# Mixture of experts on 8 cores: experts taken in order of load with less room for the lighter ones, weights and tokens gathered by index

## The edit

The tokens that chose each expert are counted, the experts are ranked by that count, and rank r gets a fixed room of ROOM[r] tokens: 5248 slots in 46 tiles instead of 8192 in 64. Since the expert of a rank is known only at run time, its matrices are fetched by GpSimd with indirect DMAs, 128 rows of 8 KB each. The slot table in DRAM and the scatter are gone; VectorE and TensorE build a list of token numbers by slot with comparisons and small matmuls, and GpSimd gathers tokens by that list, 128 rows of 2 KB a tile. TensorE turns each tile with 8 transposes into one PSUM bank, and VectorE copies it to SBUF; the tiles of rank r + 1 are turned between the gate and up steps of rank r. On the GpSimd queue the gate and up matrices of a rank stand ahead of its token tiles, and its down matrix behind them. Matmuls of gate and up have ROOM[r] columns. The stores of result rows move from GpSimd's to SyncE's queue, the down product cycles over three PSUM banks instead of four, and the shares of the two experts are computed at the start of the expert stage.

```diff
-NSLOT = NEXP * CAP
-NJ = CAP // 128
-OVF_AT = float(CAP)
+ROOM = [512, 448, 448, 384, 384, 352, 320, 320, 288, 288, 288, 256, 256, 256, 224, 224]
+TILES = [(n + 127) // 128 for n in ROOM]
+FIRST = [sum(TILES[:r]) for r in range(NEXP + 1)]
+NT = FIRST[NEXP]
+ROW = [sum(ROOM[:r]) for r in range(NEXP + 1)]
+NO_TILE = 999.0
...
+def slot_tile(t):
+
+    r = max(r for r in range(NEXP) if FIRST[r] <= t)
+    j = t - FIRST[r]
+    return r, j, min(128, ROOM[r] - 128 * j)
...
-    xs_d = nc.dram_tensor("xs_scratch", [NSLOT, 1024], BF16).ap()
+    iota_d = din("iota", [128, 128], BF16)
+    rk_d = din("rk", [128, 354])
     hm_d = nc.dram_tensor("hm_scratch", [2048, 1024], BF16).ap()
-    wgb_d = nc.dram_tensor("wg_scratch", [16, 128, 4096], BF16).ap()
-    wub_d = nc.dram_tensor("wu_scratch", [16, 128, 4096], BF16).ap()
-    wdb_d = nc.dram_tensor("wd_scratch", [16, 128, 4096], BF16).ap()
-    ys_d = nc.dram_tensor("ys_scratch", [NSLOT, 1024], F32).ap()
+    wgb_d = nc.dram_tensor("wg_scratch", [2048, 4096], BF16).ap()
+    wub_d = nc.dram_tensor("wu_scratch", [2048, 4096], BF16).ap()
+    wdb_d = nc.dram_tensor("wd_scratch", [2048, 4096], BF16).ap()
+    ys_d = nc.dram_tensor("ys_scratch", [ROW[NEXP], 1024], F32).ap()
...
-        def clear_slots(e, s, part):
-
-            half = NSLOT // 256
-            for r in range(half):
-                e.wait_ge(s["powered"], NS * r // half + 1)
-                q = part * half + r
-                e.dma_start(out=xs_d[q * 128:(q + 1) * 128, :], in_=zeros_d).then_inc(xs_clear, 16)
...
+            def weight_rows(e, w_d, r, out, landed):
+
+                e.indirect_dma_start(out=out[:].rearrange("p a b -> p (a b)"), out_offset=None, in_=w_d[:, :],
+                                     in_offset=bass.IndirectOffsetOnAxis(ap=widx[:, r:r + 1], axis=0),
+                                     bounds_check=bcreg, oob_is_err=False).then_inc(landed, 16)
+
+            def token_rows(e, t):
+
+                m = slot_tile(t)[2]
+                e.indirect_dma_start(out=xg[t % 4][0:m, :], out_offset=None, in_=hm_d[:, :],
+                                     in_offset=bass.IndirectOffsetOnAxis(ap=ids[0:m, t:t + 1], axis=0),
+                                     bounds_check=bcreg, oob_is_err=False).then_inc(xg_in[t % 4], 16)
...
-                        def scatter(m):
-                            e.wait_ge(pos_ok, m + 1)
-                            e.wait_ge(hmb_ok, 4 * m + 4)
-                            for tk in range(4 * m, 4 * m + 4):
-                                for k in range(2):
-                                    e.indirect_dma_start(out=xs_d[:, :],
-                                                         out_offset=bass.IndirectOffsetOnAxis(ap=pos[:, k, tk:tk + 1], axis=0),
-                                                         in_=hmb[:, tk, :], in_offset=None, bounds_check=bcreg, oob_is_err=False
-                                                         ).then_inc(scattered, 16)
-
-                        e.reg_mov(bcreg, NSLOT - 1)
-                        e.wait_ge(xs_clear, 16 * (NSLOT // 128))
+                        e.reg_mov(bcreg, 2047)
                         for tk in range(16):
                             e.wait_ge(hm_ok, tk + 1)
-                            e.tensor_copy(out=hmb[:, tk, :], in_=hm32[tk % 2][:]).then_inc(hmb_ok, 1)
-                            if tk >= 6 and tk % 4 == 2:
-                                scatter(tk // 4 - 1)
-                        scatter(3)
-                        e.wait_ge(scattered, 16 * 32)
+                            if tk >= 4:
+                                e.wait_ge(hm_out[tk % 4], 16 * (tk // 4))
+                            e.tensor_copy(out=hmb[tk % 4][:], in_=hm32[tk % 2][:]).then_inc(hmb_ok, 1)
+                        for ex in range(NEXP):
+                            e.wait_ge(turned16[ex], 16 * 12)
+                        e.wait_ge(widx_ok, 1)
+                        weight_rows(e, wgb_d, 0, wg0, w0_in[0])
+                        weight_rows(e, wub_d, 0, wu0, w0_in[1])
+                        for i in range(4):
+                            e.wait_ge(hm_out[i], 16 * 4)
+                        e.wait_ge(ids_ok, 1)
+                        for t in range(4):
+                            token_rows(e, t)
...
                         def place(m):
 
                             t = slice(4 * m, 4 * m + 4)
-                            e.wait_ge(ranked, m + 1)
+                            e.wait_ge(ranked, m + 2 if m == 3 else m + 1)
                             rank = banks[3][:, 64 * m:64 * m + 64].rearrange("p (a b) -> p a b", a=4)
                             e.tensor_scalar(out=okf[:], in0=rank, scalar1=float(CAP), scalar2=1.0e6, op0=ALU.is_ge, op1=ALU.mult)
                             step(e.tensor_tensor(out=slotf[:], in0=rank, in1=ebase[:, t, :], op=ALU.add))
                             step(e.tensor_tensor(out=slotf[:], in0=slotf[:], in1=okf[:], op=ALU.add))
                             step(e.tensor_tensor(out=psel[:], in0=oh[:, :, t, :],
                                                  in1=slotf[:].unsqueeze(1).broadcast_to([128, 2, 4, 16]), op=ALU.mult))
-                            step(e.tensor_reduce(out=posf[:], in_=psel[:], axis=AX.X, op=ALU.add))
-                            e.tensor_copy(out=pos[:, :, t], in_=posf[:]).then_inc(pos_ok, 1)
-                            e.wait_ge(pos_ok, m + 1)
+                            step(e.tensor_reduce(out=posall[:, :, t], in_=psel[:], axis=AX.X, op=ALU.add))
+                            step(e.tensor_copy(out=posi[:], in_=posall[:, :, t]))
+                            e.tensor_scalar(out=qri[:, 0], in0=posi[:], scalar1=7, scalar2=None, op0=ALU.logical_shift_right)
+                            step(e.tensor_scalar(out=qri[:, 1], in0=posi[:], scalar1=127, scalar2=None, op0=ALU.bitwise_and))
+                            step(e.tensor_copy(out=qrf[:], in_=qri[:]))
+                            q8, r8 = [qrf[:, i].rearrange("p k t -> p (k t)").unsqueeze(2) for i in range(2)]
+                            if m >= 1:
+                                e.wait_ge(tabled, m)
+                            step(e.tensor_tensor(out=hit[:], in0=iota[:, 0:64].unsqueeze(1).broadcast_to([128, 8, 64]),
+                                                 in1=q8.broadcast_to([128, 8, 64]), op=ALU.is_equal))
+                            e.tensor_scalar(out=who[:, :, 0:64], in0=hit[:], scalar1=pcol, scalar2=None, op0=ALU.mult)
+                            e.tensor_tensor(out=who[:].rearrange("p (k t) n -> p k t n", k=2)[:, :, :, 64:128],
+                                            in0=hit[:].rearrange("p (k t) n -> p k t n", k=2),
+                                            in1=tkc[:, t].unsqueeze(1).unsqueeze(3).broadcast_to([128, 2, 4, 64]), op=ALU.mult)
+                            e.tensor_tensor(out=where[:], in0=iota[:].unsqueeze(1).broadcast_to([128, 8, 128]),
+                                            in1=r8.broadcast_to([128, 8, 128]), op=ALU.is_equal).then_inc(located, 1)
+
+                        def keep_table(m):
+                            e.wait_ge(tabled, m + 1)
+                            e.tensor_copy(out=table[:, m, :], in_=banks[3][:, 256:384]).then_inc(table_ok, 1)
+
+                        def order_experts():
+
+                            e.wait_ge(ranked, 4)
+                            step(e.tensor_copy(out=count[:], in_=banks[2][:, 0:16]))
+                            step(e.scalar_tensor_tensor(out=key[:], in0=count[:], scalar=16.0, in1=tie, op0=ALU.mult, op1=ALU.add))
+                            step(e.tensor_tensor(out=above[:], in0=key[:].unsqueeze(1).broadcast_to([128, 16, 16]),
+                                                 in1=key[:].unsqueeze(2).broadcast_to([128, 16, 16]), op=ALU.is_gt))
+                            step(e.tensor_reduce(out=rho[:], in_=above[:], axis=AX.X, op=ALU.add))
+                            step(e.tensor_tensor(out=byrho[:], in0=rho[:].unsqueeze(1).broadcast_to([128, 16, 16]),
+                                                 in1=iota16.unsqueeze(2).broadcast_to([128, 16, 16]), op=ALU.is_equal))
+                            step(e.tensor_tensor(out=scr[:], in0=byrho[:], in1=e128.unsqueeze(1).broadcast_to([128, 16, 16]), op=ALU.mult))
+                            step(e.tensor_reduce(out=widf[:], in_=scr[:], axis=AX.X, op=ALU.add))
+                            e.tensor_scalar(out=widx[:], in0=widf[:], scalar1=pcol, scalar2=None, op0=ALU.add).then_inc(widx_ok, 1)
+                            step(e.scalar_tensor_tensor(out=scr[:], in0=byrho[:], scalar=1.0, in1=tile_of, op0=ALU.mult, op1=ALU.mult,
+                                                        accum_out=mine[:, 0:1]))
+                            e.tensor_scalar(out=pick[:], in0=iota[:, 0:NT], scalar1=mine[:, 0:1], scalar2=weigh2,
+                                            op0=ALU.is_equal, op1=ALU.mult).then_inc(pick_ok, 1)
+
```

(243 more changed lines are left out.)

187 lines of the change are left out of this document (121 added, 66 removed).

## The program it belongs to

```python
D_MODEL = 1024; N_GROUPS = 4; EXPERTS_PER_GROUP = 4; N_EXPERTS = 16
TOP_K_IN_GROUP = 2; D_EXPERT = 512

def _hier_moe(h, wg_r, bg_r, we_r, be_r, w_gate, w_up, w_down):
    g_probs = jax.nn.softmax((h @ wg_r) + bg_r, axis=-1)
    g_w, g_idx = lax.top_k(g_probs, 1)
    e_logits = ((h @ we_r) + be_r).reshape(-1, N_GROUPS, EXPERTS_PER_GROUP)
    sel = jnp.take_along_axis(e_logits, g_idx[:, :, None], axis=1)[:, 0]
    top_v, top_i = lax.top_k(sel, TOP_K_IN_GROUP)
    weights = g_w * jax.nn.softmax(top_v, axis=-1)
    expert_ids = g_idx * EXPERTS_PER_GROUP + top_i
    combine = jnp.sum(jax.nn.one_hot(expert_ids, N_EXPERTS) * weights[:, :, None], axis=1)
    y = jnp.zeros_like(h)
    for e in range(N_EXPERTS):
        a = jax.nn.silu(h @ w_gate[e]) * (h @ w_up[e])
        y = y + combine[:, e:e + 1] * (a @ w_down[e])
    return y
...
hm = _rmsnorm(x, norm_ffn_g[l])
x = x + _hier_moe(hm, ...)
return _rmsnorm(x, norm_final_g)
```

## Baseline

| | us |
|---|---|
| median of 3 timed runs | 1594.31 |
| lowest, highest | 1587.02, 1596.18 |
| profiled execution, its own time | 1589.86 |
| its span, slowest core | 1588.3 |
| its span, fastest core | 1556.5 |
| PE busy | 1287.3 (81%) |
| ACT busy | 809.4 (51%) |
| DVE busy | 694.2 (44%) |
| POOL busy | 307.8 (19%) |
| DMA moved in the span | 248.92 MB, mean 157 GB/s |

### One profiled run, no edit

One profiled execution on the slowest core, in us unless ns is written; L12 is line 12 of the kernel. 1 busy time (PEld: TensorE's weight loads), 2 busy tenths in 40 slices (PEclk: granted clock), 3 DMA queues, 4 the chain that ended last, 5 costly groups with the idle time before them and its releaser, 6 DMA issues. The chain is left out here.

```text
span 1588.3 us, 31547 instructions; the slowest of 8 cores (1556.5 to 1588.3 us)
## 1 busy us (share of the span) xinstructions
PE 1287.3 (81%) x11134; PEld 700.9 (44%) x11134; DVE 694.2 (44%) x1518; ACT 809.4 (51%) x1086; POOL 307.8 (19%) x412
## 2 busy tenths in 40 slices
PE   1899998999899799967787876988299999999600
PEld 0444444566556444434444443665244444444200
DVE  2566653555555621135556462444122222222278
ACT  2244438899898422259999987443022222222122
POOL 0233331111111111111111111133401110001161
PEclk9999998999999899979899988988599999999855
DMA  9433306899798546459899997543499999999397
GB/s 187 109 116 121 107 1 102 105 118 115 102 117 107 84 48 72 66 74 113 108 115 114 119 109 123 186 157 121 139 290 264 284 305 307 301 299 309 130 305 319
DMA packets 145230, 248.92 MB, mean 157 GB/s; under 512 B 78000, under 2 KB 85040, under 8 KB 137904
## 3 DMA queue, kind: packets, MB, share of 16 engines
q0 software_dynamic: 52608, 117.48, 43.3%
q1 hardware_dynamic: 92464, 129.35, 31.0%
HBM read 234.22 MB, written 121.63 MB: 224 GB/s over the span
## 5 line engine op out<-in xcount | busy, mean ns | idle before, releaser
L208 PE MATMUL pair<-s_QT,s_KT 64*128 64x256 bf16 (+1 forms) x2304 | 237.5, 282 | 56.0 <-ACT s_PTf L189 39.4
L189 ACT ACTIVATE s_PT<-pair 128x1024 bf16<-128x1024 f32 (+1 forms) x288 | 263.3, 1030 | 25.7 <-PE pair L208 25.0
L189 ACT ACTIVATE s_PTf<-pair 128x1024 bf16<-128x1024 f32 (+1 forms) x288 | 264.6, 1031 | 18.6 <-PE pair L208 16.8
L659 PE MATMUL bank<-s_V,s_PT 128*128 128x129 bf16 x2240 | 183.6, 226 | 16.5 <-issue 10.7
L659 PEld LDWEIGHTS bank<-s_V,s_PT 128*128 128x128 bf16 x2240 | 132.4, 100 | 78.7 <-issue 78.3
L896 PE MATMUL bank<-s_Vp,s_PTf 128*128 128x65 bf16 x2240 | 127.0, 201 | 16.2 <-DVE s_PTf L199 11.1
L1270 DVE TENSOR_TENSOR s_aT<-s_sg,pair 128x512 bf16<-128x512 f32 x64 | 44.0, 687 | 219.5 <-PE pair L146 219.5
L208 PEld LDWEIGHTS pair<-s_QT,s_KT 64*128 64x128 bf16 x2304 | 79.6, 95 | 119.9 <-issue 89.0
L896 PEld LDWEIGHTS bank<-s_Vp,s_PTf 128*128 128x128 bf16 x2240 | 91.1, 101 | 82.7 <-issue 82.2
L146 PE MATMUL bank<-s_Otok,s_hT 128*128 128x512 bf16 x512 | 122.4, 383 | 0.0
L1265 ACT ACTIVATE s_sg<-pair 128x512 f32<-128x512 f32 x64 | 38.2, 597 | 163.4 <-PE pair L146 163.4
(11 more groups left out here) (181 smaller groups left out, 1810.2 us busy)
## 6 DMA issues: line engine op xcount, KB each, us to landing
ys_scratch<-s_ysb POOLq DMA_DIRECT2D x64, 512.0 KB, 11.9
s_Otok<-xb SPq DMA_DIRECT2D x32, 512.0 KB, 4.0
xs_scratch<-zeros SPq DMA_DIRECT2D x64, 256.0 KB, 7.0
wg_scratch<-wg POOLq DMA_DIRECT2D x64, 256.0 KB, 7.1
wu_scratch<-wu POOLq DMA_DIRECT2D x64, 256.0 KB, 7.3
wd_scratch<-wd POOLq DMA_DIRECT2D x64, 256.0 KB, 8.1
s_wdb<-wd_scratch SPq DMA_DIRECT2D x16, 1024.0 KB, 13.5
s_xc<-xb SPq DMA_DIRECT2D x16, 512.0 KB, 4.0
```

The lines of the kernel that those rows point to most:

```text
L189: e.activation(out=PT[:, g % RING, :].rearrange("p (z n) -> p z n", z=2)[:, :, 0:n], in_=pairs[g % 2][:, :].rearrange("p (z n) -> p z n", ...
L208: mm = e.matmul(out=banks[2 * (g % 2) + z][:, k * 256:(k + 1) * 256 - q0], lhsT=KT[64 * z:64 * z + 64, st["d"], kb * 128:(kb + 1) * 128], ...
L659: mm = e.matmul(out=banks[4 + 2 * (u % 2) + z][:, q * 129:(q + 1) * 129], lhsT=PT[:, g % RING, at0:at0 + 128], rhs=V[:, st["kb"] + k, st[" ...
```

## A guess before measuring

The expert stage was taken as bound by TensorE, with DMA close behind. The terms -80 - 31 + 33 + 8 + 50 - 14 = -34 us took 1594 to 1560 us, range 1515 to 1602.

## On the chip

Change in run time: -0.55%.

The kernel is faster by half a per cent: median 1590.32 us against 1596.99 us in 20 runs of each, the ratio is 0.9945, 95% interval 0.9919 to 0.9972. The forecast was 1560 us. In the profiled executions the slowest core has the same span, 1588.4 us against 1588.3.

The account below looks back on a forecast made before the run.

Parts of the forecast that it names:

- TensorE's work shrinks with the columns and tiles: Expert stage: gate and up 221.0 to 141.4 us, 80 less; down from 64 tiles to 46, 110.6 to 79.5 us, 31 less.
- The product 221.0 x 5248/8192: Expert stage: gate and up time scaled by the columns left, given as 141.4 us, 80 less.
- The transposes: Expert stage: 46 x 8 new on TensorE, 0.8 us a tile, at most 36 us more; 33 taken.
- The added tail of routing: Routing tail: loses the scatter, gains ranking, token list and four turned tiles; with DVE steps in the loop, 8 us more.
- the forecast's 31: Expert stage, down product: 64 tiles become 46, 110.6 to 79.5 us, 31 us less.
- the sum for the expert stage: Expert stage: 80 and 31 us less work, 33 more for transposes, 50 more waits, 14 of present waits taken off.
- the waits for the first token tile: Expert stage: TensorE waits some 3 to 5 us in most ranks for a tile queued behind 2 MB, 50 us in all.
- 14 us of waits: Expert stage: waits of about 14 us before the change, taken off in the sum.
- the landing: Expert stage: a rank's two matrices, 13.52 us beside other traffic before, estimated at 11 to 13 us without the transposing loads.
- the sentence on a slower end: About 1612 us if every rank waits 6 us or more for its first tile and stops lower TensorE's clock; slower 0.14.

## Review

### Why the prediction was wrong in size

The main cause: the whole saving of the expert stage is spent in a loop through GpSimd's DMA queue. The last gate and up matmuls of a rank release the buffers of a later rank's matrices; GpSimd then asks for 2 MB, and for that rank's first token tile behind them; TensorE, in order, comes to the transposes of this tile before it has landed, and cannot go on to the gate and up steps that would release the next buffers. TensorE stood idle for 79.6 us of the stage's 342.7 (6.1 of 328.6 before). With the tokens asked for first, and nothing else changed, the kernel took 1505.28 us, ratio to before 0.9441 against 0.9945, and the time from first to last gate product fell from 342.7 to 263.1 us. With 1 MB ahead of the tile it took 1522.51 us.

Point by point:

- That TensorE's work shrinks with the columns and tiles was right. 16 matmuls of 384 and of 352 columns took 2.60 and 2.39 us at full clock, in proportion to 3.45 us (a quarter of 13.81) at 512; a down tile kept its cost, 5.18 us for three against 6.91 for four (the three in the kernel in which TensorE was kept busy). The product 221.0 x 5248/8192 is 141.6, not 141.4, which changes nothing.
- The transposes were put at 33 us. They take 0.45 us a tile between matmuls at full clock, 21 us for 46, and a copy takes 0.69 us where 1.4 was assumed.
- The added tail of routing was put at 8 us, and 7.5 were measured (47.3 to 54.8 us); with the copies in it assumed at twice their cost, that the size fits is in part luck. At the end 6 us came back: the last rank has two down tiles instead of four, 3.5 us that stand in the forecast's 31 already, and its last store landed in 3.01 us on the slowest core, against 5.63 before, which the prediction had not counted.
- **The step that failed** is the sum for the expert stage: it put the waits for the first token tile at 50 us, took off 14 us of waits that it saw before, added both to the shortened work, and put the clock at nothing. TensorE's idle time rose by 73.5 us (6.1 to 79.6) where the sum has 36; its busy time fell by 59.4 us (322.5 to 263.1) where the sum has 78 (80 and 31 less, 33 more). These two misses, 37.5 and 18.6 us, are the 56 us by which the stage missed its forecast, 42 us less than before (it took 14 more). The 14 us could not be saved: in this stage TensorE waited 2.7 to 9.5 us in all, over the cores, before the change.
- The mechanism of that wait was the right one, and so was the landing, put at 11 to 13 us (12.7 were measured from the end of the step before), and in a middle rank the wait of 4.1 us. But the wait is a remainder: the loop's length is the landing plus the steps after the tile, 12.7 + 10.8 = 23.5 us in that rank, and what TensorE does meanwhile (down product, one step) drops out. So a lighter rank, with less to do ahead of the transposes, waits longer: 7.4 to 8.0 us in the last three on the slowest core, where the forecast had 3 to 5 in most. Its waits for tiles add up to 66.6 us, and to up to 80.7 on other cores. The saving of down tiles and of one gate and up step in four can shorten nothing while the landing takes longer than they do.
- The sum left the clock out; it stood only in the sentence on a slower end. The mean granted clock was between the two levels of 1.2 and 2.4 GHz, 0.83 of full speed from 1360 us on, and 1.00 between 1280 and 1320 us before the change. The 16 matmuls after a stop of 4.1 us took 4.08 us, the next 16 of that size 2.39. With matmuls without use in the stops the clock stayed at 1.00 and the time was 1571.43 us, ratio 0.9851, with 15.6 us less for the stage. The Trainium skill, "TensorE: Matmul & The Clock Gate", section "HAM oscillation — how this bites in real kernels", describes a loop whose DMA waits put the clock back at each turn. The trace agrees for ten of the slowest core's 14 stops: behind each of the ten of 4.1 to 8.0 us the eight transposes took 1.01 us, behind two of 1.4 and 1.7 us they took 0.61.
- The order on the queue costs 79.6 us of the stage (342.7 against 263.1 with the tokens first), waits and lost clock together (that this equals TensorE's idle time is chance): with the tokens first TensorE was busy for 241.7 us, 80.8 less than before, so the forecast of its work was near, and idle for 21.4, and it then waited 17.8 us on the slowest core for matrices. Filling the stops gave back 15.6 of the 79.6 us. Even without the wait for tiles the stage is longer than the sum without its 50 us (236.6), since it then waits for matrices.
- Why it ended a little faster all the same, which was forecast for another reason and is luck: removing the stores of zeros, 16.8 MB in all, made attention 18.5 us shorter. The prediction had attention unchanged. With only that clearing put back, attention went from 705.4 to 725.9 us (723.9 before) and the kernel to 1605.25 us, ratio 1.0070, so the rest of the change is worth nothing or a loss.

What stays open is how the stores slow attention. In their presence TensorE has, over the cores, 14 to 26 us of pauses in which it waits for nothing that the profile shows, against 0.2 to 7.0 us without them, and ScalarE waits for its scores more (on core 2 28.0 us before the change, 11.1 after it, 31.9 with the stores put back). The Trainium skill, "Runtime: NRT & Kernel Launch", section "Instruction fetch mechanics", says that each engine's instructions are themselves streamed by DMA, in blocks, at a cost that is mostly hidden. Late blocks behind a busy DMA would look like these pauses; no run here separates that from other contention. That the added DVE work in the routing loop cost nothing (133.8 to 132.6 us) was read from the traces and not tested; nor was the cause of the last store's faster landing.

### What to carry to other kernels

Before work is cut in an in-order pipeline, draw the loop from the release of a buffer to the next release of the same kind: if it passes through a queue, its length is the issues, the bytes ahead of the first thing that is needed, and the work behind that, and only cuts in these shorten it. On one queue, what is needed first and has its buffer free goes ahead of the large prefetch; here this order alone was worth 85 us (1590.32 to 1505.28), while the ranked and shrunk experts without it made their stage 14 us longer. And a DMA that nobody in that stage waits for is not free: 64 stores of 256 KB of zeros cost 20 us of a stage that seemed bound by compute.

### What the hardware showed that was not expected

- 16.8 MB of stores spread over attention lengthened it by 18 to 20 us of 724, though DMA was not full: from 250 to 950 us its share was 0.80 to 0.82 on the 8 cores before the change and 0.65 to 0.69 after it. With the stores TensorE had more unexplained pauses, of up to 3.2 us on the core shown.
- Eight transposes of 128x128 in bf16 took 0.45 us between matmuls at full clock; behind a stop they took 0.61 us at full clock and 1.01 at the lower one; a VectorE copy of 128x1024 in bf16 from PSUM took 690 ns, as long as one of 128x512 in f32.
- Matmuls without use in the stops kept the clock at 1.00 and took 15.6 us off the stage, although the DMA they waited beside came no sooner (9.87 to 10.24 us after their issue in three loops, 8.31 to 11.04 without them).
